# Attention by two batches at a time, with five probability buffers and later gate tanhs

### What is the reference?

```python
proj = jnp.einsum('bsd,de->bse', h, w_in[l])
q, k, v, glu, gates = jnp.split(proj, SPLIT_POINTS, axis=-1)
q = apply_rope(...); k = apply_rope(...)
# 8 heads, two score maps c each, query blocks of 128, keys up to the block's end
s = jnp.einsum('bhcqd,bhckd->bhcqk', qb, kb) * HEAD_DIM ** -0.5
s = jnp.where(mask, s, neg)                      # causal by chunks of 64
p = jax.nn.softmax(s, axis=-1)
a = p[:, :, 0] - lam * p[:, :, 1]
att = jnp.einsum('bhqk,bhkv->bhqv', a, v)
att = rms_norm(att, subln_g[l]) * (1.0 - lam_init)
...                                              # conv branch: conv
g = jax.nn.sigmoid(gates + b_gate[l])
g_att, g_conv = jnp.split(g, 2, axis=-1)
mixed = jnp.einsum('bsd,de->bse', g_att * att + g_conv * conv, w_out[l])
h = layer_norm(DEEPNORM_ALPHA * h + mixed, ln1_g[l], ln1_b[l])
...                                              # MLP and second layer norm
```

### Which lines change?

TensorE takes slots in pairs: the scores of two batches, the pieces of both slots, the values of both batches. `PT` becomes a ring of five. ScalarE takes two exponentials in a row, and the tanhs of a pair's gates come after the next pair's exponentials. VectorE takes a slot's rotations ahead of the difference that was ahead of them. Two of the MLP's four `hr` buffers move to another place in SBUF, since `PT` needs more room.

```diff
+NP = 5
...
-    k.PT = r.several(3, "PT", [128, 2, 512], BF16)
+    k.PT = r.several(NP, "PT", [128, 2, 512], BF16)
...
+    k.hr = r.several(2, "hr", [128, 512], F32)
...
-    k.hr = r.several(4, "hr", [128, 512], F32)
+    k.hr += r.several(2, "hrb", [128, 512], F32)
...
     def values(b):
-        pt = k.PT[b.n % 3]
+        pt = k.PT[b.n % NP]
...
     scores(slots[0].b)
     scores(slots[1].b)
-    for n, slot in enumerate(slots):
+    for n in range(0, len(slots), 2):
         if n + 2 < len(slots):
             scores(slots[n + 2].b)
-        for u, half in slot.pieces:
+            scores(slots[n + 3].b)
+        for u, half in slots[n].pieces + slots[n + 1].pieces:
             unit(u, half)
-        values(slot.b)
+        values(slots[n].b)
+        values(slots[n + 1].b)
     mix(0)
...
     def exponential(b):
         n = len(b.slots) * 128
         ac.wait_ge(s["s_score"], b.n + 1)
-        if b.n >= 3:
-            ac.wait_ge(s["s_pv"], b.n - 2)
-        ac.activation(out=k.PT[b.n % 3][:, :, 0:n], ...
+        if b.n >= NP:
+            ac.wait_ge(s["s_pv"], b.n - NP + 1)
+        ac.activation(out=k.PT[b.n % NP][:, :, 0:n], ...
...
-    late = []
-    for slot in slots:
-        exponential(slot.b)
-        for u in late:
-            sigmoid(u)
-        late = slot.done("gate")
-    for u in late:
+    for n in range(0, len(slots), 2):
+        exponential(slots[n].b)
+        exponential(slots[n + 1].b)
+        if n >= 2:
+            for u in slots[n - 2].done("gate") + slots[n - 1].done("gate"):
+                sigmoid(u)
+    for u in slots[-2].done("gate") + slots[-1].done("gate"):
         sigmoid(u)
...
     def mask(b):
         n = len(b.slots) * 128
-        pt = k.PT[b.n % 3][:, :, n - 256:n]
+        pt = k.PT[b.n % NP][:, :, n - 256:n]
...
         if b.last:
             mask(b)
+        for u in slot.done("proj"):
+            rope(u)
         if diff is not None:
             difference(diff)
             norm.append((n + 2, diff))
         diff = b if b.last else None
-        for u in slot.done("proj"):
-            rope(u)
```

More of the change, by code:

```diff
@@ L948, in exponential @@
         ac.wait_ge(s["s_score"], b.n + 1)
-        if b.n >= 3:
-            ac.wait_ge(s["s_pv"], b.n - 2)
-        ac.activation(out=k.PT[b.n % 3][:, :, 0:n], in_=P8[:, 2 * b.buf:2 * b.buf + 2, 0:n], func=AF.Exp, bias=cst[:, 0:1],
+        if b.n >= NP:
+            ac.wait_ge(s["s_pv"], b.n - NP + 1)
+        ac.activation(out=k.PT[b.n % NP][:, :, 0:n], in_=P8[:, 2 * b.buf:2 * b.buf + 2, 0:n], func=AF.Exp, bias=cst[:, 0:1],
                       scale=0.125).then_inc(s["s_exp"], 1)
```

### What does the profiler show before the change?

How to read it: one execution, slowest core, us unless ns; L and a number is a source line. 1 busy time by engine, 2 the same in 40 slices (tenths; PEclk the granted TensorE clock), 3 DMA queues, 4 the chain that set the end, 5 groups by cost and what they waited for, 6 DMA issues and landing times.

```text
span 1950.7 us, 42619 instructions; the slowest of 8 cores (1933.1 to 1950.7 us)
## 1 busy us (share of the span) xinstructions
PE 1691.1 (87%) x15488; PEld 1027.9 (53%) x15488; DVE 925.4 (47%) x2445; ACT 876.1 (45%) x1047; POOL 446.3 (23%) x960
## 2 busy tenths in 40 slices
PE   3478954439999999999999999998959999999998
PEld 1255533215676766666666666665524444444443
DVE  1475322203555556465555646553354547175344
ACT  0021242431577766766667666666823123041120
POOL 3022221413334333343333433231000000000000
PEclk9789977779999999999999999999979999999999
DMA  9965444621426223441432412027144555655552
GB/s 149 187 159 160 136 124 122 101 65 28 55 40 87 41 43 66 61 77 32 77 56 37 77 18 32 18 35 157 21 132 151 173 172 163 183 198 145 168 183 83
DMA packets 161275, 195.74 MB, mean 100 GB/s; under 512 B 124080, under 2 KB 137904, under 8 KB 150192
## 3 DMA queue, kind: packets, MB, share of 16 engines
q1 hardware_dynamic: 137536, 130.39, 25.8%
q0 software_dynamic: 23536, 62.63, 16.9%
HBM read 189.54 MB, written 45.09 MB: 120 GB/s over the span
## 4 chain that ended last, share of the span: by engine, by line
PE 75%; DVE 8%; DMA 6%; issue 5%; ACT 3%; SPq 2%; POOL 1%; DVEq 0%; ACTq 0%; POOLq 0%
PE P L727 15%; PE P L770 12%; PE P L832 11%; PE P L863 10%; PE P L751 9%; PE P L731 6%; PE P L647 3%; PE P L695 2%; PE P L793 2%; PE P L664 2%; ACT cm L913 2%; PE P L852 1%; SPq L359 1%; DVE Wm L1072 1%; DMA xo_bf<-xoT 1%
## 5 line engine op out<-in xcount | busy, mean ns | idle before, releaser
L951 ACT ACTIVATE PT<-P,cst 128x1024 bf16<-128x1024 f32 (+1 forms) x576 | 599.1, 1066 | 151.2 <-PE P L751 145.9
L770 PE MATMUL P<-VX,PT 128*128 128x129 bf16 x4352 | 353.9, 222 | 23.5 <-DVE PT L1184 23.2
L770 PEld LDWEIGHTS P<-VX,PT 128*128 128x128 bf16 x4352 | 293.8, 99 | 91.0 <-issue 37.2
L751 PE MATMUL P<-KQ 64*128 64x128 bf16 x4352 | 229.9, 220 | 15.0 <-ACT PT L951 7.7
L1174 DVE CAST VX<-P 128x128 bf16<-128x128 f32 x256 | 74.5, 291 | 281.3 <-PE P L727 281.2
L727 PE MATMUL P<-wqkv,xo_bf 128*128 128x384 bf16 x1024 | 206.4, 329 | 0.0
L547 POOL TENSOR_TENSOR kq<-ra,rb 128x64 bf16<-128x64 f32 (+1 forms) x256 | 103.8, 405 | 426.7 <-DVE rb L1178 426.3
L1002 ACT ACTIVATE hr<-P,cst 128x512 f32<-128x512 f32 x128 | 86.4, 685 | 208.0 <-PE P L832 206.5
L751 PEld LDWEIGHTS P<-KQ 64*128 64x128 bf16 x4352 | 130.5, 95 | 80.4 <-issue 22.8
L727 PE MATMUL P<-wqkv,xn_bf 128*128 128x256 bf16 x1024 | 152.0, 276 | 0.0
L832 PE MATMUL P<-h1T,W 128*128 128x512 bf16 x608 | 134.1, 382 | 16.2 <-DMA h1T<-h1b 16.2
(11 more groups left out here) (117 smaller groups left out, 1958.6 us busy)
## 6 DMA issues: line engine op xcount, KB each, us to landing
W<-wfb SPq DMA_DIRECT2D x39, 1024.0 KB, 5.9
Wb<-wfb SPq DMA_DIRECT2D x25, 1024.0 KB, 6.1
wfb<-w_ff POOLq DMA_DIRECT2D x16, 1024.0 KB, 8.4
wd<-Wm SPq DMA_DIRECT2D x8, 1280.0 KB, 5.6
Wm<-wd SPq DMA_DIRECT2D x8, 1280.0 KB, 7.1
xo<-xown POOLq DMA_DIRECT2D x16, 512.0 KB, 4.6
y<-h POOLq DMA_DIRECT2D x16, 512.0 KB, 3.4
wqkv<-w_qkv POOLq DMA_DIRECT2D x8, 768.0 KB, 7.5
```

What stands on the lines that cost most here:

```text
L751: mm = pe.matmul(P8[:, 2 * b.buf + c, i * 128:(i + 1) * 128], KQ[64 * c:64 * c + 64, key_block(sl), :], KQ[64 * c:64 * c + 64, 3 * b.j + 1 ...
L770: mm = pe.matmul(P8[:, 4 + b.jj % 2, c * 129:(c + 1) * 129], pt[:, c, i * 128:(i + 1) * 128], k.VX[b.h % 2][:, sl, 0:129], start=(b.first ...
L951: ac.activation(out=k.PT[b.n % 3][:, :, 0:n], in_=P8[:, 2 * b.buf:2 * b.buf + 2, 0:n], func=AF.Exp, bias=cst[:, 0:1], scale=0.125).then_in ...
```

### What were the times without the change?

| what | value |
|---|---|
| time, median of 3 runs (lowest to highest) | 1953.37 us (1952.33 to 1963.03) |
| the profiled execution: time, span of its slowest core | 1951.69 us, 1950.7 us |
| spans of the 8 cores | 1933.1 to 1950.7 us |
| TensorE busy | 1691.1 us, 87% of the span |
| VectorE, ScalarE, GpSimd busy | 925.4 us (47%), 876.1 us (45%), 446.3 us (23%) |
| share of TensorE in the chain that ended last | 75% |
| score matmuls (L751) | 4352, 229.9 us busy |
| value matmuls (L770) | 4352, 353.9 us busy |
| exponentials (L951) | 576, mean 1066 ns, 599.1 us busy |

### What happened to the run time?

New time over old: 0.9935, so faster.

The changed kernel takes 1941.55 us (median) against 1953.01 us of the kernel before in the same session: a ratio of 0.9935, 95% interval 0.9915 to 0.9954. The forecast was 1927. The times in us are medians of all executions of a kernel, and the ratios compare only those executions in which neither half of the chip was held at a lower clock than the other. Rows are of the slowest core of a kernel's profiled execution (core 7 before, core 2 after), unless another core is named.

The account below looks back on a forecast made before the run. The prediction took TensorE to bound attention through seven of eight heads; 1953 us less 52 for fixed parts plus 26 for waits (masks 18, exponentials 8) gave about 1927 us, 8 times in 10 between 1897 and 1956.

Parts of the forecast that it names:

- TensorE bounds attention: Attention, seven of eight heads: TensorE busy 98.64 of 100 us, so only its shorter list or changed waits pay.
- Each group of matmuls has a fixed part: TensorE's score and value groups in attention: pairing saves some 0.18 us a pair, about 52 us over 288 pairs.
- The masks of second batches: TensorE's values waiting for VectorE's masks behind a piece's rotations: 60 to 70 waits of 0.6 us, about 18 us more.
- Two exponentials awaited in a row: TensorE waiting for two ScalarE exponentials before a pair's pieces: about 8 us, mostly in the last head.
- The sum, 26 us won: Whole kernel: 1953 us less 52 for fixed parts, plus 26 for waits, about 1927 us.
- The strongest way to the other side: Attention: fixed part comes to nothing, masks cost 36 us more, exponentials 8: 1997 us; chance of slower 0.12.

### Why the forecast had the right side and half its size missing

The main cause of the measured outcome: halving TensorE's changes between scores (64 rows of weights) and other matmuls (128 rows) won about 55 us of attention, and some 41 us of that were given back, nearly all in waits. Most of it, 26 us, went into waits for the causal masks, because VectorE works through its list in order and a pair's second mask stood behind the pair's rotations, differences and norms. Shown by moving those masks ahead of the pair's other VectorE work, with TensorE's list as it was: 1904.6 us instead of 1941.6, against 1953.0 for the kernel before. The masks are not all of the loss: with no masks at all the paired kernel was 28.6 us faster than the unpaired one, not 55, and TensorE's waits for exponentials were 17.8 us against 8.1.

- **TensorE bounds attention, so only its own list and its waits count.** Right. It was busy 97 to 100 of 100 us before, in the heads that carry projections. Five probability buffers alone, with every list in the old order, took 1954.7 us, a ratio of 1.0006.
- **Each group of matmuls has a fixed part, 0.18 us for a pair of score and value groups, times 288 pairs: 52 us won.** Right in size: attention has 573 changes to and from scores instead of 1147, 54 us instead of 109 at 0.09 to 0.10 us each, while the matmuls themselves, counted by their rate within a group, stayed at 750 us. The reason was only half right. The fixed part is no part of every group: it is paid where scores follow other matmuls or are followed by them, 0.09 to 0.10 us each time. With scores taken singly and the values still paired (masks first) there were 1065 changes again, and the kernel took 1921.6 us against 1904.6 with both paired, though TensorE waited 9 us less for ScalarE. The Trainium skill, "TensorEngine Tiling (Array Packing)", section "Key Properties", says that a change of tiling mode drains TensorE; it gives no price. The trace agrees: scores use 64 rows of the array, all that surrounds them 128, and the time is lost just there; no run changed the rows alone, so the rows as the reason stay argued.
- **The masks of second batches cost 18 us more, as 60 to 70 waits of 0.6 us against 36.** This is the step that failed: they cost 26 us more over attention (24 by the list of waits, 47.1 against 23.2), in 47 waits of 1.0 us, up to 2.4. I had put only the rotation of one piece ahead of the mask. In fact VectorE's list there also holds differences and norms, and a norm stands up to 1.45 us for GpSimd's root of a difference. The change had also put that difference behind the rotations, so that the root came later still, and the forecast gave this reorder no price at all. With the old order of VectorE's list put back alone the kernel took 1929.0 us, close to the forecast of 1927, and the mask waits were 36 us, close to the 40 that the forecast comes to. So the reorder, 12 to 16 us, is about as large as the miss of 14.5; since that kernel's ratio has an interval from 0.979 to 0.992, its size is no better known, and so near a match may be in part luck. On core 7 four of the seven longest waits were followed by a stretch at the lower clock (granted clock 0.51, the level of 1.2 GHz), 1.6 us each.
- **Two exponentials awaited in a row cost 8 us.** Somewhat too little: 11 us more over attention, in 38 waits against 12. The place was wrong: in the last head, where most of it was looked for, the time lost at such waits stayed at 6 to 7 us, and the growth came in the heads before it.
- **The sum, 26 us won.** The fixed parts brought 3 us more than forecast, the masks cost 8 more, the exponentials 3 more, and small gaps and the lower clock 4 to 5 that were not forecast: about 13 us less won in all, so attention became 13.5 us shorter (on one core) and the kernel 11.5. The forecast was a difference of 52 and 26, and an error of half of the smaller number halved it. The range from 1897 to 1956 held the time.
- **The strongest way to the other side: the fixed part of a group is an effect of the modelled ends and comes to nothing, so nothing is won.** Refuted: without any masks the paired kernel took 1904.9 us and the unpaired one 1933.5.

### What carries over to other kernels?

When a change makes the busiest engine take its work in larger pieces, read the other engines' lists in the new order: for each result that the busy engine will wait for, count everything that now stands ahead of it, with that work's own waits on a third engine. The result that the bottleneck needs next goes first in an in-order list; here the place of one mask in each pair was worth 37 us, three times the change itself. And a forecast that is a small difference of a large gain and a large loss should have its chances and its size set by the errors of both.

### What did the runs show of the hardware?

- Between scores and other matmuls, a change costs 0.09 us into the scores and 0.10 out of them: four matmuls of 384 columns take 0.66 us to the next start when 128-row value matmuls follow and 0.76 when 64-row scores follow. In attention 1147 such changes came to about 109 of 913 us.
- Start to start, four score matmuls of 64 rows and 128 columns take 0.22 us, eight 0.34 and sixteen 0.57: about 0.03 us each once a group runs, about half of the 0.055 us that would be estimated for 128 columns from the rate of the 256-column pieces (0.11 us each). The two halves of a group use different halves of the array's rows. The Trainium skill, "TensorE: Matmul & The Clock Gate", section "The mechanism" of its part on row and column tiling, has matmuls in different row groups overlap, and these starts agree.
- A wait costs more than its row in the list of waits shows: the list counts from the modelled end of the matmul before, about 0.16 us later than the next group could have started (eight values end 0.63 us after their start, but the next eight could start after 0.47). Counted from start to start, the 23.2 us of mask waits before are 29.4, and the 47.3 after (both core 7) are 55.7.
